# Norm-and-add stages: squares summed with tokens on partitions, three-column root and reciprocal, spread back by the identity

### Which function is being tuned?

```
def rmsnorm(x, g):
    y = x * rsqrt(mean(x * x, axis=-1) + 1e-6)
    return y * g

h = x + 0.5 * rmsnorm(swiglu(rmsnorm(x, g1), wg, wu, wd), g2)      # n = 0
u = rmsnorm(h, g3)
h = h + rmsnorm([conv | pool | sparse attention](u @ w_in) @ w_out, g4)   # n = 1
h = h + 0.5 * rmsnorm(swiglu(rmsnorm(h, g5), ...), g6)             # n = 2
```

### What was edited?

The squares become the stationary operand (128 tokens at a time, three blocks for 264 tokens, the last one reaching into the following tile) and a single column of ones is the moving one, so the sum of token t of block b stands on partition t, column b. Root and reciprocal act on these three columns (`rs`). PE then multiplies each column, broadcast over 128 stationary columns, by the identity, which puts the value of every token on all partitions again; ACT copies that from PSUM to `rstd_post`. PE's filler matmuls fall from 9 to 6 and start after that copy.

```diff
-WARM = 9
+WARM = 6
...
+        rs = place("rs", [128, 3], F32)
 # ACT, post
-                act.activation(rstd_post[:, :], PS[:, 0, 0:NT], ACT.Sqrt,
+                act.activation(rs[:, :], PS[:, 0, 0:3], ACT.Sqrt,
                                scale=four / D, bias=epsb[:, at:at + 1]).then_inc(sem["rms_post"], 1)
+                act.wait_ge(sem["spread"], at_layer(L, "spread", n + 1))
+                act.activation(rstd_post[:, :], PS[:, 0, 0:NT], ACT.Copy).then_inc(sem["rms_out"], 1)
 # DVE, post
                 dve.wait_ge(sem["rms_post"], at_layer(L, "rms_post", n + 1))
-                after(L, step(L, dve.reciprocal(rstd_post[:, :], rstd_post[:, :])))
+                dve.reciprocal(rs[:, :], rs[:, :]).then_inc(sem["r_post"], 1)
+                dve.wait_ge(sem["rms_out"], at_layer(L, "rms_out", n + 1))
 # PE, post_sums
                 pe.wait_ge(sem["y_out"], at_layer(L, "y_out", n + 1))
+                pe.wait_ge(tables, 48)
+                squares = sq[:, :, :].rearrange("p a b -> p (a b)")
                 for d in range(0, KD, 2):
                     pe.wait_ge(sem["y_sum"], at_layer(L, "y_sum", 4 * n + d // 2 + 1))
-                    ins = pe.matmul(PS[:, 0, 0:NT], ones, sq[:, d, :], start=(d == 0), stop=(d == KD - 2))
+                    for b in range(3):
+                        first = d * NT + 128 * b
+                        ins = pe.matmul(PS[:, 0, b:b + 1], squares[:, first:first + 128], ones[:, 0:1],
+                                        start=(d == 0 and b == 0), stop=(d == KD - 2), skip_group_check=True)
                 ins.then_inc(sem["mm_post"], 1)
-
-                pe.wait_ge(tables, 48)
-                pe.wait_ge(sem["rms_post"], at_layer(L, "rms_post", n + 1))
+                pe.wait_ge(sem["r_post"], at_layer(L, "r_post", n + 1))
+                for b in range(3):
+                    ins = pe.matmul(PS[:, 0, 128 * b:min(128 * b + 128, NT)], rs[:, b:b + 1].to_broadcast([128, 128]),
+                                    ident[:, 0:min(128, NT - 128 * b)], start=True, stop=True)
+                ins.then_inc(sem["spread"], 1)
+
+                pe.wait_ge(sem["rms_out"], at_layer(L, "rms_out", n + 1))
                 for _ in range(WARM):
                     pe.matmul(PS[:, 0, NT:512], ones, con[:, C_COS:C_COS + 512 - NT], start=True, stop=True)
```

More of the change, by code:

```diff
@@ L77 @@
     gs=2 * KF, silu=2 * KF, us=2 * KF, mid=2 * KF, h_hi=2 * KF, h_lo=2 * KF,
-    y_done=14, y_out=3, sq_post=24, y_sum=12, mm_post=3, rms_post=3, y_new=24, h_new=24,
+    y_done=14, y_out=3, sq_post=24, y_sum=12, mm_post=3, rms_post=3, r_post=3, spread=3, rms_out=3, y_new=24, h_new=24,
     x_all=8, x_hi=24, x_lo=24, sq_pre=24, mm_pre=24, rms_pre=3, rstd=3,
```

### Where does the old version spend its time?

How to read it: one execution, slowest core, us unless ns; L and a number is a source line. 1 busy time by engine, 2 the same in 40 slices (tenths; PEclk the granted TensorE clock), 3 DMA queues, 4 the chain that set the end, 5 groups by cost and what they waited for, 6 DMA issues and landing times.

```text
span 1173.0 us, 28793 instructions
## 1 busy us (share of the span) xinstructions
PE 1095.5 (93%) x9404; PEld 1034.2 (88%) x9404; DVE 757.0 (65%) x1250; ACT 531.7 (45%) x856; POOL 209.2 (18%) x245
## 2 busy tenths in 40 slices
PE   4999999999679999999989999999986799999997
PEld 4999999987458999999979999998864799999995
DVE  4666654689965666664466666448889466666546
ACT  5444433631444544443464444345215555444335
POOL 3112200411300221210041221004222022122002
PEclk9999999999979999999999999999998899999999
DMA  7445655443565355555434565563347535555541
GB/s 255 174 166 187 228 192 205 156 136 125 147 88 182 110 186 178 181 188 179 159 95 169 185 228 179 205 225 122 121 134 128 147 105 180 179 179 179 189 169 39
DMA packets 90506, 192.91 MB, mean 164 GB/s; under 512 B 12338, under 2 KB 48370, under 8 KB 90306
## 3 DMA queue, kind: packets, MB, share of 16 engines
q1 hardware_dynamic: 87426, 186.39, 49.1%
q0 software_dynamic: 3008, 5.60, 2.2%
HBM read 189.35 MB, written 2.59 MB: 164 GB/s over the span
## 4 chain that ended last, share of the span: by engine, by line
PE 50%; issue 39%; DVE 4%; POOLq 2%; ACT 2%; POOL 2%; DMA 1%; DVEq 0%; ACTq 0%; SPq 0%
PE PS L1055 14%; PE PS L1056 14%; PE PS L1057 14%; PE PS L1161 3%; PE PS L1089 2%; POOLq L1519 1%; POOL vx L1520 1%; PE PS L1104 1%; PE PS L1101 1%; PE PS L1100 1%; POOL h L1474 1%; ACT w_hi L369 1%; POOLq L1520 1%; DVE w_lo L576 1%; DVE wk L701 1%
## 5 line engine op out<-in xcount | busy, mean ns | idle before, releaser
L576 DVE TENSOR_TENSOR w_lo<-raw,w_hi 128x1024 fp32r<-128x1024 f32 x300 | 394.7, 1316 | 314.1 <-ACT w_hi L369 312.4
L1055 PE MATMUL PS<-x_hi,w_hi 128*128 128x264 f32 x1456 | 416.9, 286 | 10.5 <-DVE w_lo L576 10.5
L369 ACT ACTIVATE w_hi<-raw 128x1024 fp32r<-128x1024 f32 x300 | 315.6, 1055 | 242.9 <-PE PS L1057 219.0
L1056 PE MATMUL PS<-x_lo,w_hi 128*128 128x264 f32 x1456 | 414.6, 285 | 0.0
L1057 PE MATMUL PS<-x_hi,w_lo 128*128 128x264 f32 x1456 | 414.3, 285 | 0.0
L1055 PEld LDWEIGHTS PS<-x_hi,w_hi 128*128 128x128 f32 x1456 | 276.4, 190 | 11.7 <-DVE w_lo L576 11.3
L1056 PEld LDWEIGHTS PS<-x_lo,w_hi 128*128 128x128 f32 x1456 | 276.5, 190 | 0.1
L1057 PEld LDWEIGHTS PS<-x_hi,w_lo 128*128 128x128 f32 x1456 | 275.1, 189 | 0.0
L1055 PE MATMUL PS<-h_hi,w_hi 128*128 (+1 forms) x832 | 237.1, 285 | 3.4 <-issue 3.0
L1057 PE MATMUL PS<-h_hi,w_lo 128*128 (+1 forms) x832 | 236.9, 285 | 0.0
L1056 PE MATMUL PS<-h_lo,w_hi 128*128 (+1 forms) x832 | 236.1, 284 | 0.0
(11 more groups left out here) (271 smaller groups left out, 1048.0 us busy)
## 6 DMA issues: line engine op xcount, KB each, us to landing
raw<-in_wts SPq DMA_DIRECT2D x315, 512.0 KB, 3.8
kv<-in_kT SPq DMA_DIRECT2D x128, 64.0 KB, 2.0
kx<-in_kxT SPq DMA_DIRECT2D x128, 32.0 KB, 2.1
vx<-in_vC POOLq DMA_DIRECT2D x48, 64.0 KB, 2.4
raw<-in_vC SPq DMA_DIRECT2D x48, 64.0 KB, 2.5
h<-in_xT SPq DMA_DIRECT2D x1, 1056.0 KB, 5.1
out_yT<-h SPq DMA_DIRECT2D x8, 132.0 KB, 1.7
vx<-in_vC SPq DMA_DIRECT2D x16, 64.0 KB, 9.0
```

The source lines that it names most:

```text
L369: act.activation(w_hi[:, u % SPLIT, :], raw[:, u % RAW, :], ACT.Copy) \
L576: tt(w_lo[:, u % SPLIT, :], raw[:, u % RAW, :], w_hi[:, u % SPLIT, :].bitcast(F32), AL.subtract) \
L1055: pe.matmul(out, w_hi[:, w, cols], hi, start=start, stop=False)
L1056: pe.matmul(out, w_hi[:, w, cols], lo, start=False, stop=False)
```

### How fast was the old version?

| | before |
|---|---|
| median of 3 runs | 1177.87 us (1174.03 to 1178.01) |
| profiled execution | 1174.9 us, span 1173.0 us |
| PE busy | 1095.5 us (93%) |
| PE weight loads busy | 1034.2 us (88%) |
| DVE busy | 757.0 us (65%) |
| ACT busy | 531.7 us (45%) |
| POOL busy | 209.2 us (18%) |
| mean granted TensorE clock | 0.98 |

### What was predicted before the run?

The prediction took one serial chain after the down projection, from last sum of squares to the next layer's first matmuls, as setting the time. Fillers ending about 0.5 us late in six stages made +3 us: 1181 us, range 1174 to 1189.

### Faster or slower?

Run time went up by 1.2%.

| | before | after |
|---|---|---|
| median | 1177.63 us (4 runs, 1174.03 to 1178.01) | 1189.86 us (4 runs, 1187.96 to 1191.14) |
| ratio | 1 | 1.0118, 95% interval 1.0098 to 1.0137 |
| span of the profiled execution | 1173.0 us | 1189.2 us |
| mean granted TensorE clock | 0.98 | 0.966 |
| PE busy | 1095.5 us | 1109.9 us |

The account below looks back on a forecast made before the run.

Parts of the forecast that it names:

- Sums end 0.8 us later: Post-norm sums on PE: 24 loads of squares instead of 8 need 2.6 us plus latency, ending some 0.8 us later.
- First y: Chain from last sum to y on DVE: shorter root and reciprocal against spreading, copy and handovers; y 0.1 to 0.3 us later.
- The filler matmuls, fewer and started later: PE before the first pre-sum: six fillers start after the copy, end about 0.5 us late; six stages make +3 us.
- The clock keeps its level: TensorE clock during each stage: a fall to half speed for 2 us would cost 6 us more, 1187 us; chance a quarter.

### Why was the prediction wrong?

The forecast was 1181 us (range 1174 to 1189), the kernel took 1189.86 us, against 1177.63 us before. The main cause is the TensorE clock. In each of six stages (the norm behind each sublayer) four wide matmuls, eight records of 264 columns each in 1.94 us, became 24 records that each load 128 columns of squares and stream one column of ones, 2.73 us in all. The granted clock now drops from 1.00 to 0.50, that is from 2.4 to 1.2 GHz: in four stages 2.5 to 3.4 us after the sums begin, for 6.8 us, and in two stages 5.1 to 5.3 us after, for 3.4 us. In these stages it did not fall before. With 128 columns streamed per load instead of one (and the root reading every 128th column, nothing else changed), the clock stayed at 1.00 in all six stages of the profiled execution and the kernel took 1180.3 us, 9.5 us less. By the ratios to the kernel before, 1.0118 and 1.0037, that is 9.5 of 13.9 us.

- **Sums end 0.8 us later: right.** The sums took 2.73 to 2.79 us against 1.94.
- **First y (the scaled result of the sublayer, on DVE) 0.1 to 0.3 us later, since spreading the root's reciprocal back over the partitions and copying it out of PSUM cost what the short root and reciprocal save: right at full clock, wrong in four of this kernel's six stages.** Root 0.27 and reciprocal 0.18 us came close to the 0.2 and 0.1 forecast. With the clock at 1.00 (the kernel with 128 streamed columns) the spreading took 0.83 us and y came 4.70 us after the sums began, against 4.54 before. In the changed kernel it came at 4.60 in the two stages where the clock fell only later, and at 5.1 to 5.3 us in the other four, with a spreading of up to 1.45 us. The short reciprocal brought y forward in none.
- **The filler matmuls, fewer and started later, hold up the next sublayer's first matmul (the first pre-sum) by about 0.5 us, six stages, +3 us: right as a mechanism, too small as a sum.** With the clock at 1.00 the first pre-sum was 0.56 us late in four stages, and the last stage ended 0.15 us late. Missed was the place where the first layer turns into the second, 2.26 us late instead of 0.56. There PE's next matmul came 4.28 us after the fillers were released before (587.74 after 583.46 us), and 4.42 us after with 128 streamed columns (591.58 after 587.16), instead of 2.6 us in that kernel's other stages, although its input was ready 2.3 us earlier. The fillers were released 2.1 us later, and so PE came out of the turn later too. All terms together make 4.65 us, and that kernel measured 4.4 us over the one before by its ratio, not 3. That its 1180.3 us lie so near the forecast 1181 is in part luck: the forecast was counted from a median of 1177.9 us, and sixteen later runs of the kernel before had one of 1175.9.
- **The clock keeps its level, one chance in four that it falls, then 2 us at half speed per stage and +6 us: this step failed.** Two things were wrong. The risk was judged by a stretch of a mixer in which PE stood idle, and got one chance in four; but here the narrow sums set off the fall, and it came in every stage. In the first stage PE's records were busy 2.00 us of 2.00 when it came near. With the narrow sums put into the kernel before (one of its four wide sums kept, the other three left out), whose nine wide fillers follow 0.66 us after them, the clock fell in five of six stages and the kernel took 1192.9 us. And the size was too small: the low level did not last 2 us but 3.4 or 6.8. The trace of the kernel before already had such stretches in its mixers, of 3.4, 6.8 and 10.2 us (the longest from 334.7 to 344.9 us).

The fillers were not the burden in the changed kernel. Without any, it took 1190.2 us: PE reached its first pre-sum 2.45 us sooner in the first stage (7.44 instead of 9.89 us), at half clock, and ended the last one 0.17 us later (18.91 instead of 18.74). Nor is the idle time enough to explain it: the kernel before with six fillers held back until the reciprocal took 1183.7 us, with a fall of the clock in one stage of six in the profiled execution. Its eight runs lie in two groups, near 1180 and near 1186 us, the slower one with the lower mean clock (0.974 against 0.979), so idle time alone can cost clock as well.

The Trainium skill, "TensorE: Matmul & The Clock Gate", section "Terms", prices a stretch at the low clock at its length times the share of the clock that is missing. By it the 34.1 us at half clock in the six stages (four times 6.83 and two times 3.41) would be an estimated 17 us; measured were 9.5 us between the kernels that stream one and 128 columns. The stages show where the rest went: against 128 columns the first pre-sum came 1.6 us later in the two stages behind a mixer, where that price is 1.7 us. In the four others, where it is 3.4 us, the delay was 2.6 us in the first and fourth stage and only 1.1 us at the turn of the layers, where PE stood idle at full clock too, and the last stage's pre-sums ended only 0.5 us later. The same page, under "What's actually happening", says that the clock follows how busy the PE has been recently. Busy as this profile counts it did not protect the clock: 2.00 of 2.00 us of narrow records came ahead of the fall.

### What carries over to other kernels?

Look at the granted clock, not at PE's busy share, when a change turns wide matmuls into many loads with a column or two each: here 24 such records lowered the clock for 3.4 to 6.8 us, and streaming 128 columns per load cost 0.1 us and kept it. Before shortening one link of a chain, count what replaces it: 1.6 us less reciprocal was worth nothing behind sums 0.8 us longer, a spreading of 0.83 us at full clock, a copy of 0.39 us and two more handovers. Price filler matmuls at the clock they will get: six took 2.78 us at full clock and 4.46 to 5.28 us where it fell, and leaving them out then won nothing.

### What was not expected of the hardware?

- The low clock came with PE's records without a gap (with the narrow sums in the kernel before: 1.00 of 1.00 us busy with 11 narrow records at a clock of 1.00, then 0.62 and 0.50), and lasted 3.4 or 6.8 us, and up to 10.2 us where no fillers followed.
- A load with one streamed column and a load with 128 take almost the same time: 24 records 2.73 to 2.79 us against 2.84 us.
- At the turn from layer to layer PE's next matmul came 4.1 to 4.4 us after the last wait ahead of the fillers was met, whether 9, 6 or 4 fillers ran at full clock in between (4.28, 4.42 and 4.13 us). With no fillers, at half clock, it still came 4.0 us after the first y (593.66 after 589.66 us, PE idle for 4.46 us); with 6 or 4 fillers and 128 streamed columns the first y starts as the fillers are released. So the fillers don't seem to set this time. What PE's sequencer does there wasn't tried, and stays open.
- Why the fall lasted 3.4 us in the stages behind a mixer and 6.8 in the others, and came later there (5.1 to 5.3 us after the sums began, against 2.5 to 3.4), wasn't tried either.
